# First prompt tile projected group by group beside the sample rows in an encoder layer on eight cores

**Profiler page.** One profiled execution on the slowest core, in us unless ns is written; L12 is line 12 of the kernel. 1 busy time (PEld: TensorE's weight loads), 2 busy tenths in 40 slices (PEclk: granted clock), 3 DMA queues, 4 the chain that ended last, 5 costly groups with the idle time before them and its releaser, 6 DMA issues.

```text
span 820.8 us, 14418 instructions; the slowest of 8 cores (809.0 to 820.8 us)
## 1 busy us (share of the span) xinstructions
PE 737.3 (90%) x4329; PEld 364.9 (44%) x4329; DVE 400.0 (49%) x1006; ACT 275.2 (34%) x612; POOL 425.9 (52%) x485
## 2 busy tenths in 40 slices
PE   1459789989999997799989999999999999999993
PEld 0124345445544453454435555454555455544441
DVE  0116778978999997433211123122232121266777
ACT  0114645646565554334211211211111222153342
POOL 8012457667767777753834344332333433356675
PEclk9879999999999998999999999999999999999997
DMA  9999585586678649804295055400065300011113
GB/s 144 158 233 155 105 192 123 124 191 131 156 150 183 141 98 148 168 1 80 31 172 104 1 66 71 69 2 1 1 78 77 52 1 1 1 52 59 78 78 154
DMA packets 127483, 78.56 MB, mean 96 GB/s; under 512 B 86928, under 2 KB 115760, under 8 KB 127408
## 3 DMA queue, kind: packets, MB, share of 16 engines
q1 hardware_dynamic: 97552, 51.78, 28.3%
q0 software_dynamic: 29856, 25.86, 22.4%
HBM read 71.50 MB, written 9.47 MB: 99 GB/s over the span
## 4 chain that ended last, share of the span: by engine, by line
PE 66%; DMA 10%; DVE 7%; issue 6%; SPq 5%; POOL 3%; ACT 2%; DVEq 1%; ACTq 0%; POOLq 0%
PE pb L684 24%; PE pb L715 23%; PE pb L431 10%; DMA WA<-w_in 6%; PE pb L612 5%; DMA swaT<-o_sb 2%; DVE yacc L1255 2%; SPq L1722 1%; DMA x1T<-x1bf 1%; DVE yacc L1289 1%; DVE ylst L1261 1%; SPq L1692 1%; DMA PTall<-Pall 1%; DVE pb L1070 1%; POOL WA L1394 1%
## 5 line engine op out<-in xcount | busy, mean ns | idle before, releaser
L1591 POOL TENSOR_TENSOR hT<-hr 128x384 bf16<-128x384 bf16 (+2 forms) x160 | 140.3, 880 | 229.7 <-ACT hr L909 229.1
L431 PE MATMUL pb<-WA,xT 128*128 128x512 bf16 (+3 forms) x816 | 189.8, 382 | 42.3 <-DMA WA<-w_in 37.5
L684 PE MATMUL pb<-x1T,WA 128*128 128x384 bf16 (+2 forms) x1120 | 204.8, 343 | 9.8 <-ACT hr L909 8.4
L909 ACT ACTIVATE hr<-pb 128x384 bf16<-128x384 f32 (+2 forms) x160 | 82.5, 517 | 295.3 <-PE pb L684 285.5
L1255 DVE TENSOR_TENSOR yacc<-yacc,pb 128x512 f32<-128x512 f32 x96 | 65.8, 685 | 198.7 <-PE pb L715 198.7
L684 PEld LDWEIGHTS pb<-x1T,WA 128*128 128x128 bf16 x1120 | 109.3, 99 | 103.0 <-issue 18.4
L431 PEld LDWEIGHTS pb<-WA,xT 128*128 128x128 bf16 (+1 forms) x816 | 79.7, 103 | 126.4 <-issue 62.7
L715 PE MATMUL pb<-WB,hT 128*128 128x512 bf16 x512 | 112.1, 379 | 0.1
L715 PE MATMUL pb<-WA,hT 128*128 128x512 bf16 x512 | 112.1, 379 | 0.0
L715 PEld LDWEIGHTS pb<-WB,hT 128*128 128x128 bf16 x512 | 50.0, 98 | 60.1 <-issue 0.6
L715 PEld LDWEIGHTS pb<-WA,hT 128*128 128x128 bf16 x512 | 50.1, 98 | 59.7
(11 more groups left out here) (153 smaller groups left out, 744.4 us busy)
## 6 DMA issues: line engine op xcount, KB each, us to landing
yacc<-xpt SPq DMA_DIRECT2D x16, 512.0 KB, 4.4
yacc<-xp SPq DMA_DIRECT2D x16, 512.0 KB, 5.1
y_p<-yacc SPq DMA_DIRECT2D x15, 512.0 KB, 2.7
WA<-w_up POOLq DMA_DIRECT2D x14, 512.0 KB, 8.8
WA<-w_in POOLq DMA_DIRECT2D x5, 1024.0 KB, 31.2
WA<-w_down POOLq DMA_DIRECT2D x8, 512.0 KB, 7.0
WB<-w_down POOLq DMA_DIRECT2D x8, 512.0 KB, 6.8
yacc<-w_out POOLq DMA_DIRECT2D x2, 1024.0 KB, 43.7
```

Of the source, the lines that this page charges most:

```text
L431: ins = pe.matmul(PB[BANK[name]][0:R, 0:c1 - c0], lhsT=xT[s % 2][:, kc, 0:R], rhs=w_in_sb(name)[:, kc, :], start=(kc == 0), stop=(kc == 7))
L684: ins = pe.matmul(PB[up_bank(fc)][:, 0:ncol], lhsT=wup(bi, fc // 2)[:, kc, fc % 2 * 128:fc % 2 * 128 + 128], rhs=x1T[b][:, kc, :], start=( ...
L909: act.activation(hr[n % 2][:, 0:ncol], PB[up_bank(fc)][:, 0:ncol], AF.Relu).then_inc(a_hr, 1)
L1591: TT(hT[u % 2][:, fc, 0:ncol], hr[n % 2][:, 0:ncol], hr[n % 2][:, 0:ncol], op=ALU.mult).then_inc(g_hT, 1)
```

**Timings so far.**

- time before, median of 3 (lowest, highest): 819.56 us (818.75, 825.11)
- profiled execution, its own time: 822.34 us
- its span on the slowest core (core 3): 820.8 us
- spans of the eight cores: 809.0 to 820.8 us
- mean granted TensorE clock of core 3: 0.969
- TensorE matmul busy: 737.3 us (90%)
- GpSimd busy: 425.9 us (52%)
- VectorE busy: 400.0 us (49%)
- ScalarE busy: 275.2 us (34%)
- HBM read, written: 71.50 MB, 9.47 MB

**Task.**

```python
p = x @ w_in                                    # 1024 -> 2816: rq rk rv rg sq sk sv
rq, rk = rope(rq), rope(rk * 128 ** -0.5)       # 4 heads of 128, all dims
sq, sk = rope(sq), rope(sk)                     # 8 and 2 heads of 64, first 16 dims
# retention: o = (q k^T * decay) v + q_decay * (q S);  S = g^T S + (k * k_decay)^T v
# prompt: S starts at zero; sample rows: S starts at the state that comes in
ret = silu(rg) * group_norm(o) * gn_w
# window attention: a chunk of 64 frames reads itself and the two chunks before,
# the sample rows read 128 cached rows and each other; a learned sink in the softmax
swa = softmax_with_sink(sq sk^T / 8) sv
x = layer_norm(ALPHA * x + concat(ret, swa) @ w_out)
x = layer_norm(ALPHA * x + relu(x @ w_up) ** 2 @ w_down)
```

**Patch.** Steps 0 and 1 leave the loop. Their projections are issued in pairs, sample rows first and then the first prompt tile, for each group of w_in. Step 1 has banks of its own for five of its groups, so that the pair doesn't share one. The sample's and the first tile's sq, sk, q and k are transposed by TensorE and copied out of PSUM by VectorE in place of the DMA transposes (the sample's q and k were so before). The sample's score products come ahead of the last projections, its output products right behind them, and the loop runs from s = 1. On SyncE the loads of the sample's states, of its mask and of the norm's weights wait only for the first group of w_in; the x of step 2 is loaded behind group k instead of group g; the x of step 3 and the table of step 2 follow the sample's probability transpose. The waits are rewritten to match.

```diff
-        BANK = {"sq": 0, "skv": 1, "q": 2, "k": 0, "v": 1, "g": 2}
+        BANKS = {"sq": 0, "skv": 1, "q": 2, "k": 0, "v": 1, "g": 2}
+        BANKS_1 = {"sq": 3, "skv": 4, "q": 5, "k": 6, "v": 7, "g": 0}
+
+        def bank_of(s, name):
+
+            return BANKS_1[name] if s == 1 else BANKS[name]
+
+        FIRST_PROJ = [("sq", 0), ("skv", 0), ("sq", 1), ("skv", 1), ("q", 0), ("q", 1), ("k", 0), ("k", 1), ("v", 0), ("v", 1),
+                      ("g", 0), ("g", 1)]
+
+        def n_proj(s, name):
+
+            if s < 2:
+                return FIRST_PROJ.index((name, s)) + 1
+            return NGRP * s + GROUPS.index(name) + 1
...
-                if s >= 1:
+                if s == 2:
+                    pe.wait_ge(v_gate, 2)
+                elif s >= 3:
                     pe.wait_ge(v_rk, s)
                 proj(s, "sq")
             def proj_skv(s):
-                if s >= 1:
+                if s >= 2:
                     pe.wait_ge(a_v, s)
                 proj(s, "skv")
             def proj_q(s):
-                if s >= 1:
+                if s == 1:
+                    pe.wait_ge(v_tr, TR["sq0"])
+                if s >= 2:
                     pe.wait_ge(v_gate, s)
                 proj(s, "q")
             def proj_k(s):
-                pe.wait_ge(v_sq, s + 1)
+                if s == 1:
+                    pe.wait_ge(v_tr, TR["sq1"])
+                else:
+                    pe.wait_ge(v_sq, s + 1)
                 proj(s, "k")
             def proj_v(s):
-                pe.wait_ge(v_sk, s + 1)
+                if s != 1:
+                    pe.wait_ge(v_sk, s + 1)
                 proj(s, "v")
             def proj_g(s):
-                pe.wait_ge(v_rq, s + 1)
+                if s == 1:
+                    pe.wait_ge(v_rk, 1)
+                else:
+                    pe.wait_ge(v_rq, s + 1)
                 proj(s, "g")
...
                     pe.wait_ge(v_pvn, s)
                 if s == 0:
+                    pe.wait_ge(v_tr, TR["qk1"])
                     pe.wait_ge(a_Sb, 2)
                     pe.wait_ge(g_qtm, 2)
...
             def swa_scores(s, cc):
                 p, ci = s % 2, chunk_index(s, cc)
-                if s == NS - 1:
-                    pe.wait_ge(v_tr, TR["sq16"])
+                if s < 2 or s == NS - 1:
+                    pe.wait_ge(v_tr, TR["sq%d" % s])
                 else:
-                    pe.wait_ge(d_sq[p], 48 * (s // 2 + 1))
+                    pe.wait_ge(d_sq[p], 48 * (s // 2))
                 if ci >= 1:
                     pe.wait_ge(a_ex, ci)
                 if s == 0:
+                    pe.wait_ge(v_rk, 2)
                     pe.wait_ge(g_kS, 1)
                     pe.wait_ge(d_ckT, 32)
                     for b in range(2):
...
             def swa_values(s):
                 if s == 0:
+                    pe.wait_ge(a_v, 2)
                     pe.wait_ge(d_cv, 64)
...
-            def qk_first():
-                pe.wait_ge(d_id, 16)
-                pe.wait_ge(g_k, 1)
-                transposes(B_SC, qk_tm[0], 64, 8)
+            def sq_first(s):
+                if s == 0:
+                    pe.wait_ge(d_id, 16)
+                pe.wait_ge(v_sk, s + 1)
+                transposes(5 + s, sqk_tm, rows_of(tile_of(s)), 5)
+
+            def qk_first(s):
+                if s == 0:
+                    pe.wait_ge(v_sq, 2)
+                else:
+                    pe.wait_ge(v_sk, 2)
+                pe.wait_ge(g_k, s + 1)
+                transposes((B_SC, B_O)[s], qk_tm[s], rows_of(tile_of(s)), 8)
...
             proj_sq(0)
             proj_skv(0)
+            proj_sq(1)
+            proj_skv(1)
+            sq_first(0)
             proj_q(0)
+            sq_first(1)
+            proj_q(1)
             proj_k(0)
+            proj_k(1)
             proj_v(0)
+            proj_v(1)
+            qk_first(0)
+            qk_first(1)
+            swa_scores(0, 0)
+            ret_scores(0)
             proj_g(0)
-            qk_first()
+            proj_g(1)
+            ret_outputs(0)
...
-            for s in range(NS):
+            for s in range(1, NS):
                 nxt = s + 1 < NS
                 if nxt:
                     proj_sq(s + 1)
...
                 swa_scores(s, 0)
                 if not nxt:
                     out_proj(NS - 3)
-                if s >= 1 and nxt:
+                if nxt:
                     swa_values(s - 1)
                 if nxt:
                     proj_q(s + 1)
                 ret_scores(s)
                 if nxt:
                     proj_k(s + 1)
-                if s >= 1:
-                    swa_scores(s, 1)
+                swa_scores(s, 1)
                 if nxt:
                     proj_v(s + 1)
                 ret_outputs(s)
...
             def sq_copy(s):
                 R = rows_of(tile_of(s))
-                act.wait_ge(p_proj, NGRP * s + 1)
-                if s >= 1:
-                    act.wait_ge(d_sq[(s - 1) % 2], 48 * ((s - 1) // 2 + 1))
+                act.wait_ge(p_proj, n_proj(s, "sq"))
+                if s in (1, 2):
+                    act.wait_ge(p_tr, TR["sq%d" % (s - 1)])
+                elif s >= 3:
+                    act.wait_ge(d_sq[(s - 1) % 2], 48 * ((s - 1) // 2))
...
             sq_copy(0)
             skv_copies(0)
             x_cast(1)
+            sq_copy(1)
+            skv_copies(1)
             v_decay(0)
+            v_decay(1)
+            exps(0, 0)
+            state_cast(0)
             gate_tanh(0)
-            for s in range(NS):
+            gate_tanh(1)
+            x_cast(2)
+            sink_exp(0)
+            for s in range(1, NS):
                 nxt = s + 1 < NS
                 state_cast(s)
...
             def rope_q(s):
                 if s == 0:
                     dve.wait_ge(d_rtab[0], 16)
-                if s >= 1:
+                if s == 1:
+                    dve.wait_ge(g_q, 1)
+                if s >= 2:
                     dve.wait_ge(g_k, s)
...
             def rope_k(s):
-                dve.wait_ge(g_q, s + 1)
-                dve.wait_ge(p_proj, NGRP * s + 4)
+                if s == 1:
+                    dve.wait_ge(g_k, 1)
+                else:
+                    dve.wait_ge(g_q, max(s + 1, 2))
+                dve.wait_ge(p_proj, n_proj(s, "k"))
...
-            def qk_copy():
-                dve.wait_ge(p_tr, TR["qk"])
-                dve.tensor_copy(qkT[0][:, :, 0:64], PBb[B_SC][:, 0:512].rearrange("p (b q) -> p b q", b=8)).then_inc(v_tr, 1)
+            def sq_first_copy(s):
+                R, n = (64, 16) if s == 0 else (128, 64)
+                w = R // 2
+                dve.wait_ge(p_tr, TR["sq%d" % s])
+                dve.tensor_copy(sqT[s][:, 0:8 * n].rearrange("p (c r q) -> p r c q", c=2, r=4),
+                                PBb[5 + s][:, 0:4 * R].rearrange("p (r c w) -> p r c w", r=4, c=2)[:, :, :, 0:n])
+                sk0 = 384 if s == 0 else 0
+                dve.tensor_copy(skT[:, sk0:sk0 + R], PBb[5 + s][:, 4 * R:5 * R]).then_inc(v_tr, 1)
+
+            def qk_first_copy(s):
+                R = rows_of(tile_of(s))
+                dve.wait_ge(p_tr, TR["qk%d" % s])
+                dve.tensor_copy(qkT[s][:, :, 0:R], PBb[(B_SC, B_O)[s]][:, 0:8 * R].rearrange("p (b q) -> p b q", b=8)).then_inc(v_tr, 1)
...
             rope_sq(0)
             rope_sk(0)
+            sq_first_copy(0)
+            rope_sq(1)
+            rope_sk(1)
             rope_q(0)
+            sq_first_copy(1)
+            rope_q(1)
             rope_k(0)
+            rope_k(1)
+            qk_first_copy(0)
+            qk_first_copy(1)
+            dve.wait_ge(g_init, 1)
+            row_max(0, 0)
+            ret_mask(0)
             gate(0)
-            qk_copy()
-            dve.wait_ge(g_init, 1)
-            for s in range(NS):
+            gate(1)
+            state_update(0)
+            gn_stats(0)
+            gn_gate(0)
+            for s in range(1, NS):
...
             def sample_queries():
-                pool.wait_ge(v_tr, TR["qk"])
+                pool.wait_ge(v_tr, TR["qk0"])
                 for b in range(2):
                     pool.tensor_copy(qTm[b][:, :, b * 32:b * 32 + 16], qkT[0][:, 0:4, b * 32:b * 32 + 16]).then_inc(g_qtm, 1)
             def sample_keys():
-                pool.wait_ge(d_sq[0], 48)
+                pool.wait_ge(v_tr, TR["sq0"])
                 pool.tensor_copy(kS[:, :, 128:144], skT[:, 384:448].rearrange("p (b q) -> p b q", b=2)[:, :, 0:16]
                                  ).then_inc(g_kS, 1)
...
             pool.wait_ge(g_sink, 2)
             pool.wait_ge(d_ctab, 16)
             rope_q(0)
+            rope_q(1)
             rope_k(0)
+            rope_k(1)
             sample_keys()
-            for s in range(NS):
+            sample_queries()
+            state_scale(0)
+            sink_logits(0)
+            gn_rstd(0)
+            mix(0)
+            for s in range(1, NS):
                 nxt = s + 1 < NS
```

(107 more changed lines are left out.)

1 line of the change is left out of this document (removed).

**Outcome.** New time over old: 0.9957, so close to no change.

The changed kernel takes 816.3 us, median of 16 runs (813.42 to 820.86), beside 819.4 us for the kernel before in the same session. The ratio is 0.9957 with a 95% interval of 0.9938 to 0.9977: faster by 0.4%, about half of what was forecast. The profiled execution has a span of 818.0 us on its slowest core, core 2.

A forecast was written before the change was run, and what follows sets the result against it. TensorE's waits for input weights were taken to bound the front; moving 8.1 us of projections, transposes and 0.6 us of score products into them starts the step at 63.5 instead of 72.0 us, keeping about 7.5 us: 812.5 us, range 807 to 818.

The forecast's parts named there:

- Weights and the load beside them: Input weight stream: second tile's 0.5 MB of x beside the last two groups costs about 2 us; last weight near 55.3 us.
- What follows the last weight: TensorE after the last weight: two gate projections about 5.4 us, sample's outputs about 3 us, gates; step starts near 63.5 us.
- The head start at the gated output: End of the sample's part: its gated output ends near 67 us instead of 74.6 us.
- It moves along and neither shrinks nor grows.: The 3.5 us stall ending at 86.56 us, hanging on the gated output through SyncE and the swaT transpose, keeps its length.
- The rival: After 55 us x, output weights and transposes collide: last weight 4 us later, swaT transpose as much longer, 820 us; no separate chance.
- The sum: Whole kernel: about 7.5 us should be kept, as TensorE is nearly full later (19.7 of 20 us from 120 us).
- The states' loads: Loads of the sample's states: they only trade places within the stream; no cost was put on them.

**Why the prediction was half right.**

The kernel takes 816.3 us where it took 819.4 us. This outcome, 0.4% faster, has one source of gain and one main loss. The gain: five of the first prompt tile's six projections run inside the waits for the input weights, which takes the sample's gated output from 72.5 to 64.8 us in the median of the cores. The loss: two inputs of the next steps didn't move along with that output, and stretch the way from it to the first output projection from 27.0 to 30.5 us. One is the rotary table of step 2, which still lands 11 to 13 us after its issue at 55 to 58 us. The other is the sample's attention output, whose transpose is issued behind more work on the SyncE queue, 4.7 to 8.1 us behind the transpose of the gated output where it was 3.3 us. With the table loaded early alone the kernel took 816.6 us, with GpSimd's wait for that transpose moved behind the rotations of step 2 alone 815.3 us, with both 811.84 us. By the mean of the eight cores' spans, the steadier measure, either move alone gives 1.1 or 0.9 us and both give 3.8 us, and with both the stretch is back at 26.3 us. That last step shows the cause. The queue's part is also seen with the states' stores issued ahead of the gated output's transpose again: 812.5 us, 2.4 us less in the mean of the eight cores, 1.3 us on cores 0 to 3 (standard error 0.8 us), so its size stays open. The forecast of 812.5 us had the gain right and the loss at nothing; the measured time lies in its range because the range was wide enough for about half of the gain to go.

Point by point:

- **Weights and the load beside them.** The prediction charged 2 us for the second tile's x that now loads beside the last weight groups. The last group's first projection starts at 53.8 us in the median of the cores where it started at 52.1 us: 1.7 us. The size is right; that it comes from this load wasn't tested by itself.
- **What follows the last weight.** Two gate projections were put at 5.4 us and took 5.36 us. The next step was put at 63.5 us, 8.5 us earlier; it started at 62.18 us on the profiled core, and 8.6 us earlier in the median of the cores. Right.
- **The head start at the gated output.** Put at 7.6 us (74.6 to 67); 7.7 us in the median of the cores. Right.
- **"It moves along and neither shrinks nor grows."** This is the step that failed. The prediction let the 3.5 us stall on step 2's rotated queries, and the whole chain from the gated output to it, keep their length. The stall grew to 7.05 us on the profiled core. The forecast moved the chain as a block by the shift of its first link. But one input, the table, was tied to the queue and the weight stream and not to that link: it landed at 66 to 71 us (64 to 70 us before) while its user moved from 74.6 to 65.6 us on the profiled cores. And the states' stores, issued ahead of that queue's mix transpose before, now stand behind it and ahead of the output transpose.
- **The rival.** Given as 820 us, by weights 4 us later and a longer output transpose. The weights were 1.7 us later. The transpose was longer on the profiled core (6.83 us for 4.05 us), but not in the median of the cores (4.3 us for 5.1 us): what grew was the wait for its issue.
- **The sum.** 7.5 us were to be kept; 3.9 us were kept in the mean of the cores and 3.1 us in the time. With both waits out of the way 7.7 us were kept in the mean, so the forecast's size holds where its step holds. The last microsecond is the slowest core's distance from the mean, 4.4 us before and 5.6 us after. It was 4.6 us with both waits out of the way, and 6.2 and 5.8 us with either alone. That the late inputs make the cores drift apart fits this, but was not tested by itself.
- **The states' loads**, issued at 17 us and not at 34 us, only trade places, as argued: with them put back the kernel took 816.55 us.
- **The clock** had no term in the prediction. From 60 to 80 us the granted clock was 1.00 on every core before and is 0.83 to 1.00 after; with both moves it is 0.91 to 1.00. How much of the loss it carries stays open.

**What to carry to other kernels.**

When a stage is moved earlier, list every input of the first steps behind it and when each one lands; a small load that landed some 7 us before it was needed can be the last to arrive afterwards. A stall that a trace shows isn't worth its length: the kernel before gained nothing when its stall of some 4 us was taken away, and the changed kernel gained about 1 us in the mean of its cores from either of two moves and 3.8 us from both. So after a move that gives less than its head start, try the waits in pairs. And read more than one core: the longer transfer on the slowest core wasn't the common cause, and the table's wait, 1.6 us there, was 6.9 us on another.

**What the runs showed of the hardware.**

A table of 108 KB took 11 to 13 us from issue to landing at 55 to 58 us beside the output weights' stream, and 7.1 to 11.6 us when issued at 42 to 48 us beside the last input weights. The seven loads of such a table on core 2 of the changed kernel in the first 130 us have a median of 5.7 us, so the one beside the output weights took about twice as long. Six rows of issue on one queue, among them two stores of 256 KB and one load of 512 KB, took 4.67 us on core 2 before the queue came to the transpose that was waited for. After a wait of 3.68 us for VectorE, eight matmuls that had taken 1.90 us took 3.18 us on core 1; TensorE's granted clock from 60 to 80 us was 0.83 there and 1.00 before the change.
